# A hybrid decoder block on eight cores: PSUM sums for dilations 1 and 4, half of the W1 casts beside attention, and another order of the first loads

### Which function is being tuned?

```python
def rms_norm(x, g):
    y = x * lax.rsqrt(jnp.mean(x * x, axis=-1, keepdims=True) + EPS)
    return y * g

def chunked_spatial_gating(u, z, ln_g, ln_b, w_s, b_s):
    u = jax.nn.gelu(u)
    z = layer_norm(jax.nn.gelu(z), ln_g, ln_b)
    zc = z.reshape(B, S // CHUNK, CHUNK, G, C)
    mixed = jnp.einsum('gts,bnsgc->bntgc', w_s * causal, zc) + b_s.T[...]
    return u * mixed.reshape(B, S, G, C)

def dilated_window_attention(q, k, v, slopes, window, dilation):
    # per residue class: 128-query blocks over [previous, current] key block
    scores = jnp.einsum('brhnqd,brhnkd->brhnqk', qs, kb) + alibi
    p = jnp.exp(scores - m)                 # m: row maximum
    l = jnp.sum(p, axis=-1)
    o = jnp.einsum('brhnqk,brhnkd->brhnqd', p, vb) / l
    return o, m + jnp.log(l)

def reference(...):
    proj = rms_norm(h, norm1_g) @ w_in      # q, k, v (12 heads), u, z
    outs, lses = zip(*[dilated_window_attention(q, k, v, slopes, w, d)
                       for w, d in ((128, 1), (512, 4), (2048, 16))])
    attn = sum(softmax(lses) * outs)
    gmlp = chunked_spatial_gating(u, z, ...)
    mixed = concatenate([rms_norm(attn, attn_out_g), rms_norm(gmlp, gmlp_out_g)])
    h = h + mixed @ w_out
    h = h + jnp.square(jax.nn.relu(rms_norm(h, norm2_g) @ w_ff1)) @ w_ff2
    return rms_norm(h, final_norm_g)
```

### Which lines change?

1. The slots of dilations 1 and 4 are interleaved: slots 4t and 4t+1 are dilation 1, 4t+2 and 4t+3 dilation 4, of the same quarter t of the tokens. Dilation 4 now takes four residues of one block instead of four blocks of one residue. The four units of a quarter sum in PSUM, banks 4 and 5 (one per head), and DVE copies the two banks to `acc` once, after the fourth. Dilation 16 keeps its 8 adds. `acc` gets 16 operations a pass instead of 24.
2. With four residues a unit of dilation 4 has four 128-column matmuls per head in QK and PV, where it had one of 256 and two of 128 columns.
3. `vaug` is loaded in five parts instead of three. The fetch of the denominators, the store and the broadcast of the reciprocals move from GpSimd's DMA queue to SP's, and `reciprocals` to slot 8 of the pass.
4. W1 groups 0 to 3 are cast DRAM to DRAM in passes 7 to 10 and loaded as bf16; groups 4 to 7 are cast into SBUF and stored as before.
5. At the start x tile 0 is loaded ahead of `g1`, `wuz` without waiting, six small constants later, `wkv` in smaller steps; the own v products begin in the third group (J = 2).

```diff
+V_PARTS = [(0, 0, 8, 5), (0, 8, 17, 13), (1, 0, 2, 7), (1, 2, 5, 15), (2, 0, 2, 23)]
...
-    OWN_SLOTS = [(1, 2), (1, 3)] + [(J, i) for J in (2, 4, 5, 7, 8, 10, 11) for i in range(4)]
+    OWN_SLOTS = [(2, 2), (2, 3)] + [(J, i) for J in (4, 5, 7, 8, 10, 11) for i in range(4)]
...
-            return OWN_V[64 * n // 30:64 * (n + 1) // 30]
+            return OWN_V[64 * n // 26:64 * (n + 1) // 26]
...
     def rdn_slot(P):
-        return 4 if P == 11 else 6
+        return 8
...
-    W1_N = {n: 16 * len([m for m in range(0 if n < 8 else 8, n + 1) if w1_buf(m) == w1_buf(n)]) for n in range(64)}
+    W1_CAST = (4, 5, 6, 7)
+    W1_N = {n: 16 * len([m for m in range(n + 1) if w1_buf(m) == w1_buf(n) and (m in W1_CAST) == (n in W1_CAST)]) for n in range(64)}
...
-        eng.wait_ge((W1c_in if n < 8 else W1_in)[w1_buf(n)], W1_N[n])
+        eng.wait_ge((W1c_in if n in W1_CAST else W1_in)[w1_buf(n)], W1_N[n])
...
             return [[(0, 16 + 4 * g + j) for j in range(4)] for g in range(4)]
         if d == 4:
-            return [[(r, 4 + j) for j in range(4)] for r in range(4)]
+            return [[(r, 4 + t) for r in range(4)] for t in range(4)]
         return [[(4 * g + j, 1) for j in range(4)] for g in range(4)]
...
         if r1 == r:
-            return [(r, b, 128, 0, 2, True, False), (r, b - 1, 0, 0, 1, False, True), (r, b1, 384, 1, 1, False, True)]
+            return [(r, b, 128, 0, 2, True, False), (r, b - 1, 0, 0, 1, False, False), (r, b1, 384, 1, 1, False, False)]
         return [(r, b - 1, 0, 0, 1, True, False), (r, b, 128, 0, 1, False, True),
                 (r1, b1 - 1, 256, 1, 1, True, False), (r1, b1, 384, 1, 1, False, True)]
+
+    def slot_unit(k):
+
+        if k >= 16:
+            return 2, k - 16
+        t, w = divmod(k, 4)
+        return w // 2, 2 * t + w % 2
+
+    SLOT_OF = {slot_unit(k): k for k in range(24)}
+    ACC_P = 16
+
+    def acc_count(P, k, hh):
+
+        return P * ACC_P + (2 * (k // 4) + hh + 1 if k < 16 else 8 + k - 16 + 1)
...
     def unit_ix(P, pi, u):
-        return P * 24 + pi * 8 + u
+        return P * 24 + SLOT_OF[(pi, u)]
...
-        def load_values(P, pi):
+        def load_values(P, part):
             s, p = divmod(P, 6)
+            pi, b0, b1, last_slot = V_PARTS[part]
             d = PATTERNS[pi]
             if P >= 1:
-                sp.wait_ge(pv_mm, 24 * (P - 1) + 8 * (pi + 1))
-            lo = s * 2048 + FIRST_BLOCK[d] * 128 * d
-            src = vs[p, lo:s * 2048 + 4096, :]
+                sp.wait_ge(pv_mm, 24 * (P - 1) + last_slot + 1)
+            lo = s * 2048 + (FIRST_BLOCK[d] + b0) * 128 * d
+            src = vs[p, lo:lo + (b1 - b0) * 128 * d, :]
             if d == 1:
-                sp.dma_start(out=vaug[pi][:], in_=src.rearrange("(b i) c -> i b c", i=128)).then_inc(va_in[pi], 16)
+                sp.dma_start(out=vaug[pi][:, b0:b1, :], in_=src.rearrange("(b i) c -> i b c", i=128)).then_inc(va_in[part], 16)
             else:
-                sp.dma_start(out=vaug[pi][:].rearrange("p (b r) c -> p b (r c)", r=d),
-                             in_=src.rearrange("(b i r) c -> i b (r c)", i=128, r=d)).then_inc(va_in[pi], 16)
+                sp.dma_start(out=vaug[pi][:, b0 * d:b1 * d, :].rearrange("p (b r) c -> p b (r c)", r=d),
+                             in_=src.rearrange("(b i r) c -> i b (r c)", i=128, r=d)).then_inc(va_in[part], 16)
+
+        def fetch_sums(Q):
+
+            sp.wait_ge(acc_done, (Q + 1) * ACC_P)
+            sp.dma_start(out=dn[0:64, :], in_=acc[Q % 2][64:65, 0, :].rearrange("o (x j) -> o x j", j=32)).then_inc(dn_in, 16)
+            sp.dma_start(out=dn[64:128, :], in_=acc[Q % 2][0:1, 1, :].rearrange("o (x j) -> o x j", j=32)).then_inc(dn_in, 16)
+
+        def store_reciprocals(Q):
+
+            sp.wait_ge(rdn_done, Q + 1)
+            if Q >= 1:
+                sp.wait_ge(rec_in, 32 * Q)
+            sp.dma_start(out=recs[:, :].rearrange("h (x j) -> (h x) j", j=32), in_=rdn[:]).then_inc(recs_out, 16)
+
+        def broadcast_reciprocals(Q):
+            sp.wait_ge(recs_out, 16 * (Q + 1))
+            if Q >= 1:
+                sp.wait_ge(attn_done, 8 * Q)
+            for hh in range(2):
+                sp.dma_start(out=rec[64 * hh:64 * hh + 64, :], in_=recs[hh:hh + 1, :].broadcast_to([64, 2048])).then_inc(rec_in, 16)
 
         def load_halo_keys(P):
...
 
+        load_x_tile(0)
         sp.dma_start(out=g1bc[:], in_=g1_d).then_inc(g1_in, 16)
-        for a in range(NXT):
+        for a in range(1, NXT):
             load_x_tile(a)
-        for i, (dst, src) in enumerate(((wsf, ws_d), (tri, tri_d), (lng, lng_d), (bb, lnb_d), (bsT, bs_d))):
-            sp.dma_start(out=dst[:], in_=src).then_inc(gconst_in[i], 16)
-        sp.dma_start(out=gcol[:], in_=gcol_d).then_inc(gcol_in, 16)
         due = []
         for J in range(13):
             for i in range(4):
                 n = J * 4 + i
                 if n + NXT < 48:
                     load_x_tile(n + NXT)
+                if n == 4:
+                    for q, (dst, src) in enumerate(((wsf, ws_d), (tri, tri_d), (lng, lng_d), (bb, lnb_d), (bsT, bs_d))):
+                        sp.dma_start(out=dst[:], in_=src).then_inc(gconst_in[q], 16)
+                    sp.dma_start(out=gcol[:], in_=gcol_d).then_inc(gcol_in, 16)
                 for k in due:
                     store_kv(k)
                 due = stores_after(J, i)
...
-        load_values(0, 2)
+        load_values(0, 4)
         store_gate(10)
 
-        for P in range(12):
-            if P >= 1 and P + 1 < 12:
-                load_values(P, 2)
-            if P + 1 < 12:
-                load_halo_keys(P + 1)
-            if P == 11:
-                load_values(P, 2)
-                break
+        for P in range(11):
+            if P >= 1:
+                fetch_sums(P - 1)
+                load_values(P, 4)
+            load_halo_keys(P + 1)
+            if P >= 2:
+                store_att(P - 2)
             if P == 7:
                 sp.wait_ge(att_out, 96)
                 sp.wait_ge(gst_out, 128)
@@ -636,18 +676,21 @@
                 load_wof(0)
                 load_wof(1)
             load_values(P + 1, 0)
+            load_values(P + 1, 2)
+            if P >= 1:
+                store_reciprocals(P - 1)
+                broadcast_reciprocals(P - 1)
             if P in (8, 9):
                 load_wof(3 * P - 22)
                 load_wof(3 * P - 21)
             load_values(P + 1, 1)
+            load_values(P + 1, 3)
             if P in (8, 9):
                 load_wof(3 * P - 20)
             if P == 10:
                 sp.wait_ge(wo_done, 8)
                 sp.dma_start(out=mixT[1][:], in_=mixs[1]).then_inc(mixT_in[1], 16)
             store_keys(P + 1)
-            if P >= 1:
-                store_att(P - 1)
 
         def store_w1(g):
...
@@ -687,15 +730,24 @@
         sp.wait_ge(fill_mm, FILL_IX[("pj", 11, 0, 3)] + 1)
         for blk in range(4):
             load_x(0, blk)
+        fetch_sums(10)
+        load_values(11, 4)
+        store_att(9)
         sp.dma_start(out=g2bc[:], in_=g2_d).then_inc(g2_in, 16)
-        store_w1(0)
-        store_w1(1)
+        sp.wait_ge(pv_mm, 264)
+        issue_w1(0, 0)
+        store_reciprocals(10)
+        issue_w1(0, 1)
+        broadcast_reciprocals(10)
         store_att(10)
-        store_w1(2)
-        store_w1(3)
+        issue_w1(0, 2)
+        issue_w1(0, 3)
         sp.wait_ge(pv_mm, 288)
+        fetch_sums(11)
         for blk in range(4):
             load_x(1, blk)
+        store_reciprocals(11)
+        broadcast_reciprocals(11)
         for g in range(4, 8):
             store_w1(g)
         store_att(11)
...
         gp.dma_start(out=ident[:], in_=ident_d).then_inc(ident_in, 16)
+        gp.dma_start(out=wuz[:], in_=w_uz).then_inc(wuz_in, 16)
         gp.memset(ones1[:], 1.0).then_inc(ones1_done, 1)
         gp.dma_start(out=hm[:], in_=hmask_d).then_inc(hm_in, 16)
         for b in range(3):
             gp.memset(vst[b][:, :, 64:128], 1.0).then_inc(vst_ones, 1)
-        gp.wait_ge(ss_done, 1)
-        gp.dma_start(out=wuz[:], in_=w_uz).then_inc(wuz_in, 16)
         gp.wait_ge(hm_in, 16)
         for b in range(3, 5):
             gp.tensor_copy(out=vst[b][:, :, 64:128], in_=hm[:, :].unsqueeze(1).broadcast_to([128, 6, 64])).then_inc(vst_ones, 1)
-        gp.wait_ge(ss_done, 3)
         for p in range(6):
+            gp.wait_ge(ss_done, 3 + p)
             gp.dma_start(out=wkv[:, 1, p], in_=w_qkv[p, :, 2]).then_inc(wv_in, 16)
         for p in range(6):
-            gp.wait_ge(ss_done, 6 + p)
+            gp.wait_ge(ss_done, 9 + p)
             gp.dma_start(out=wkv[:, 0, p], in_=w_qkv[p, :, 1]).then_inc(wk_in, 16)
         z_center(0)
...
         for P in range(12):
-            if P == 11:
-                gp.wait_ge(pv_mm, 264)
-                load_w1(0)
-                load_w1(1)
-            if P >= 1:
-                fetch_sums(P - 1)
-                store_reciprocals(P - 1)
```

(141 more changed lines are left out.)

### Where does the old version spend its time?

How to read it: one execution, slowest core, us unless ns; L and a number is a source line. 1 busy time by engine, 2 the same in 40 slices (tenths; PEclk the granted TensorE clock), 3 DMA queues, 4 the chain that set the end, 5 groups by cost and what they waited for, 6 DMA issues and landing times.

```text
span 1852.4 us, 33165 instructions; the slowest of 8 cores (1838.6 to 1852.4 us)
## 1 busy us (share of the span) xinstructions
PE 1707.6 (92%) x11460; PEld 890.3 (48%) x11460; DVE 840.5 (45%) x1122; ACT 773.7 (42%) x1361; POOL 600.8 (32%) x509
## 2 busy tenths in 40 slices
PE   3999999989899897477999999999999999999997
PEld 2555555655455554243444444444444444444443
DVE  3676653989789799562314024023041141230102
ACT  3766755867577686242213123123032131231311
POOL 2212222245434345153314224224133142341330
PEclk8999999999899899788999999999999999999999
DMA  9765647788989785848556444642653564435333
GB/s 233 185 191 166 176 119 185 184 187 197 214 191 226 191 229 169 217 103 210 177 185 237 153 164 162 227 165 86 239 186 122 182 227 165 168 145 206 133 128 114
DMA packets 146385, 330.70 MB, mean 179 GB/s; under 512 B 72672, under 2 KB 90528, under 8 KB 134064
## 3 DMA queue, kind: packets, MB, share of 16 engines
q1 hardware_dynamic: 135984, 283.54, 46.9%
q0 software_dynamic: 10240, 45.03, 13.8%
HBM read 306.16 MB, written 62.59 MB: 199 GB/s over the span
## 4 chain that ended last, share of the span: by engine, by line
PE 81%; DMA 8%; issue 4%; DVE 4%; POOL 1%; ACT 1%; SPq 0%; DVEq 0%; ACTq 0%; POOLq 0%
PE ps L1112 24%; PE ps L1036 23%; PE ps L955 7%; PE ps L997 6%; PE ps L1016 6%; PE ps L1079 5%; PE ps L930 3%; PE ps L1060 3%; PE ps L946 2%; DMA dn<-acc 2%; DMA vaug<-vs 2%; DMA xt<-x_own 1%; POOL att L788 1%; DMA h<-x_res 1%; DVE P L1472 1%
## 5 line engine op out<-in xcount | busy, mean ns | idle before, releaser
L1112 PE MATMUL ps<-W2b,aT 128*128 128x512 bf16 x2048 | 443.3, 379 | 0.0
L1036 PE MATMUL ps<-hn2T,W1b 128*128 128x512 bf16 x1984 | 441.7, 380 | 0.0
L812 POOL TENSOR_TENSOR aT<-rl 128x512 bf16<-128x512 f32 x256 | 274.7, 1083 | 482.0 <-ACT rl L1283 481.6
L1247 ACT ACTIVATE P<-ps 128x1024 bf16<-128x1024 f32 x288 | 279.6, 1023 | 154.5 <-PE ps L1060 154.2
L1112 PEld LDWEIGHTS ps<-W2b,aT 128*128 128x128 bf16 x2048 | 200.4, 98 | 241.6
L1036 PEld LDWEIGHTS ps<-hn2T,W1b 128*128 128x128 bf16 x1984 | 193.9, 98 | 232.8 <-issue 3.7
L1283 ACT ACTIVATE rl<-ps 128x512 f32<-128x512 f32 x256 | 151.7, 598 | 299.9 <-PE ps L1036 258.5
L1517 DVE TENSOR_TENSOR h<-h,ps 128x512 f32<-128x512 f32 x64 | 44.0, 688 | 508.9 <-PE ps L1112 508.9
L1472 DVE TENSOR_TENSOR P<-P,wt 128x1024 bf16<-128x1024 bf16 x288 | 242.4, 854 | 46.5 <-ACT P L1247 40.3
L997 PE MATMUL ps<-hnT,wqk 128*128 128x512 bf16 x768 | 217.7, 391 | 5.0 <-issue 5.0
L1079 PE MATMUL ps<-P,vaug 128*128 128x128 bf16 (+1 forms) x1920 | 180.9, 234 | 38.2 <-DVE acc L1499 21.4
(11 more groups left out here) (97 smaller groups left out, 1381.7 us busy)
## 6 DMA issues: line engine op xcount, KB each, us to landing
W2b<-w2s SPq DMA_DIRECT2D x128, 512.0 KB, 6.5
W1b<-w1s SPq DMA_DIRECT2D x56, 1024.0 KB, 8.8
vaug<-vs SPq DMA_DIRECT2D x12, 1536.0 KB, 10.6
xt<-x_own SPq DMA_DIRECT2D x32, 512.0 KB, 5.1
h<-x_res SPq DMA_DIRECT2D x32, 512.0 KB, 8.5
out<-ot SPq DMA_DIRECT2D x32, 512.0 KB, 5.4
vs<-vst SPq DMA_DIRECT2D x48, 288.0 KB, 2.8
rec<-recs POOLq DMA_DIRECT2D x24, 512.0 KB, 6.6
```

The source lines that it names most:

```text
L812: gp.tensor_tensor(out=aT[:, f, :], in0=rl[n % 2][:], in1=rl[n % 2][:], op=ALU.mult).then_inc(aT_done, 1)
L1036: m = pe.matmul(ps[:, bk, :], lhsT=W1b[w1_buf(n)][:, c, cc * 128:(cc + 1) * 128], rhs=hn2T[T % 2][:, c, :], start=c == 0, stop=c == 7)
L1112: m = pe.matmul(ps[:, blk, :], lhsT=aT[:, f, blk * 128:(blk + 1) * 128], rhs=W2b[n % NW2][:, cc, :], start=g == 0 and cc == 0, stop=g == 7 ...
L1247: act.activation(out=P2[U % 4][:], in_=ps[:, sA:sA + 2, :], func=AF.Exp).then_inc(exp_done, 1)
```

### What were the times without the change?

| | |
|---|---|
| time, median of 3 | 1861.21 us |
| the profiled execution | 1853.47 us, span 1852.4 us |
| PE busy, whole span | 1707.6 us (92%) |
| DVE / ACT / POOL busy | 840.5 / 773.7 / 600.8 us |
| 490 to 550 us: PE / DVE busy of 60 us, DMA share | 50.77 / 50.19, 0.87 |
| 550 to 610 us: PE / DVE busy of 60 us, DMA share | 55.35 / 53.66, 0.93 |
| 0 to 46 us: PE busy, granted clock, DMA share | 17.22 us, 0.89, 0.96 |
| 730 to 790 us: PE busy of 60 us, granted clock | 30.84 us, 0.83 |
| 850 to 900 us: PE busy of 50 us, granted clock | 36.49 us, 0.83 |
| 900 to 1100 us: PE busy | 200.0 us |

### Did it help?

The kernel now needs 1.6% more time.

The changed kernel took 1896.13 us (median of 4, 1892.05 to 1899.8) beside 1863.24 us for the kernel before in the same measurement. The ratio is 1.0165, with a 95% interval of 1.0137 to 1.0193: slower, by about 31 us. Some executions ran with a lower clock on half of the chip and are left out of every ratio, which leaves the third experiment a single execution.

What follows compares the result with a forecast made beforehand. In attention TensorE and DVE were nearly equally loaded, and TensorE would become the limit alone; the first stage was DMA-bound. Gains 30 + 5 + 15 + 8 + 4 - 4 = 58 us gave 1803 us, range 1772 to 1838 us.

Steps and rivals of the forecast that it cites:

- the rival: SP's queue stops at reciprocals' waits, W1 casts load DMA; values 5 us late in ten passes: about 1875 us; slower 0.04.
- The PSUM sums give back about 30 us of 36 us of waits, and 5 us of clock: Attention passes: fewer DVE adds return about 30 us of TensorE's accumulation waits, and 5 us from fewer low-clock stretches.
- x tiles of pass 11 come earlier: 15 us; the last denominators: 8 us: Pass 11: earlier W1 casts and x loads return about 15 us, earlier fetch of its denominators some 8 us.
- The first stage returns 4 us: First stage, bound by DMA bandwidth: the new load order returns some 4 us of 13.2 us for first x tiles.
- 192 more matmuls each in QK and PV cost 4 us: Attention's QK and PV: 192 more matmuls each, with the same columns, cost about 4 us together, as an estimate.

Runs made afterwards that it cites:

- the third experiment: The changed kernel with the first-stage loads, weights' loads and own v product slots of the kernel before; its one execution took 1879.95 us.

### Why was the prediction wrong?

The forecast was 1803 us, faster by 58 us; the kernel became 1.0165 times as long (1896.13 beside 1863.24 us).

**The main cause.** The fetch of the softmax denominators, the store of their reciprocals and the broadcast were moved from GpSimd's queue into SP's in-order list. In the list the store of att stands ahead of two value loads, these ahead of the reciprocals' store, and that ahead of the broadcast, while the scaling on GpSimd that makes att needs the broadcast of the turn before. This is a loop: two value-load issues (5 us), a 16 KB store that lands in 15.57 us, a broadcast of 6.93 us and a scaling of 12 us, 41.2 us a turn on core 6 where TensorE could do a pass in 33 to 35 us. The list also holds back the loads behind these waits, which is where pass 8 lost its time. With those transfers back on GpSimd's queue alone, the ratio fell from 1.0165 to 1.0068 and the mean span of the cores by 26.9 of the 36.7 us lost. With them left on SP but the att store moved behind the reciprocals' store (and, in pass 7, the load of mixT and two of the output weights behind the broadcast), the ratio was 1.0008. Put into the kernel before by themselves, they made it 1.0341 times as long. The sum of the forecast had no term for this move; it stood only in the rival.

**Why pass 8.** It took 67.0 us instead of 39.6 us on the mean core, the largest part of the loss. TensorE's waits in it rose from 7.2 to 27.3 us: 12.6 us of them for values (0.7 us before) and 8.3 us for ScalarE (none before), while the waits for the copies and adds were 5.1 us (5.9 us before). Most of the rest goes with the clock: 0.81 was granted instead of 0.92 in this pass, and TensorE's busy time rose from 33.7 to 39.6 us. Core 6 shows both late loads. Value loads were issued only at 624.17 us, since SP waited 15.38 us for att's store to land ahead of a load of mixT, and TensorE then waited 10.0 us. ScalarE waited 14.3 us for the output weights, whose load stood in SP's list behind the broadcast and left at 688.90 us. The W1 casts of these passes add to it: without them the pass took 50.3 us, and with them but the denominators on GpSimd 47.4 us. How much each would cost with the other absent is not separated further.

**"The PSUM sums give back about 30 us of 36 us of waits, and 5 us of clock."** This step failed even without the new loop. The sums alone in the kernel before gave a ratio of 1.0009 (0.998 to 1.0038), and TensorE's waits for the accumulations fell only from 39.9 to 34.6 us on the mean of the cores (on core 0, whose 36 us the forecast used, they were 37.1 us instead of 35.7 us). The mean granted clock was 0.977 both times, so the 5 us of clock didn't come either. I had averaged DVE's work over the pass. The relief of 65 us is real, but it falls into slots 0 to 15. These took 24.05 us instead of 24.53 us, and TensorE was busy for 22.6 of them before already, so there was little to win in them. Slots 16 to 23 still need 0.854 + 0.679 = 1.53 us of DVE each, and took 13.14 us instead of 13.28 us. Passes 0 to 7 gained 4.9 us together, and pass 11 lost 3.5 us, where the wait for the copies rose from 0.8 to 5.3 us.

**"x tiles of pass 11 come earlier: 15 us; the last denominators: 8 us."** The direction was right and the size too large: pass 11 got shorter by 9.7 us and all that follows by 3.9 us, 13.6 us instead of 23 us. The waits that the forecast priced did go: in pass 11 TensorE's wait for the residual h fell from 18.6 us to nearly nothing, and after it from 11.8 to 5.0 us (means of the cores). What the sum left out are the waits that came in their place: 7.6 us more for the copies in pass 11 (4.5 us more with the PSUM sums alone), and 3.4 us more for the normalised h after it. With the W1 casts put back into pass 11 it took 85.4 us again, since the wait for the normalised h in it rose from 10.0 to 20.5 us, so the shorter pass 11 comes from moving the casts. It was paid for in pass 8.

**"The first stage returns 4 us."** Wrong sign: attention started 6.8 us later (317.4 instead of 310.6 us), and with the old loads it started at 309.9 us again. I had seen that the first 46 us are bound by the DMA (share 0.96, after the change 0.97), but not drawn the likely consequence: loading wuz earlier takes the same bandwidth from the x tiles. This fits the trace of core 0, where TensorE's first group of transposes started at 10.23 us instead of 12.85 us, but the second at 18.96 us instead of 14.18 us. No run moved wuz alone, so its share isn't shown.

**"192 more matmuls each in QK and PV cost 4 us."** The 4 us had no row behind them. With the sums alone these matmuls kept TensorE busy for 284.3 us instead of 277.2 us, 7.1 us more, nearly all of it in PV; its whole busy time rose by 0.7 us only. The term was small, as forecast, and its effect on the time can't be told from nothing.

**The rival.** I named SP's list stopping at the waits for the reciprocals, and gave a slower kernel a chance of 0.04. The price I put on it, 5 us in ten passes, I took from nowhere in the trace, and it doesn't give the time that I named: 1803 + 50 = 1853 us would still have been faster, not 1875 us. The rows that would have priced it were at hand: in the kernel before the dilation-4 values landed in 16.5 us, the broadcast in 6.6 us, and 8 scalings took 1.58 us each. With the small store landing behind such a load that is 16.5 + 6.6 + 12.7 = 35.8 us, nearly the 37.8 us of a pass, before any issuing or waiting.

The Trainium skill, "DMA: Bandwidth & Descriptors", section "Issuing engines are not separate DMA queues", says that DMAs share the same 16 engines whoever issues them, and that issuing from several engines saves only issue time. For total bandwidth no run here speaks against it, but for one small transfer's latency the measurement decides otherwise. The reciprocals' store landed in a median of 13.5 us on SP's queue and 3.4 us on GpSimd's (core 6). As means of all cores it took 11.7 us, 4.2 us of them the issue itself, and 3.6 us with 0.6 us of issue, so 7.5 and 3.0 us remain when the issue is taken off. The section "Queues, rings and completion order" of the same page says that on each DMA engine descriptors are consumed in the order of their ring and that the engine takes turns between the queues' rings. The two landings agree with it: on SP's queue the store stood behind value loads, on GpSimd's it did not.

### What carries over to other kernels?

Before transfers move to another engine's queue, write down that queue's list for one turn of the loop with every wait, and look for a cycle: add up issue, landing, and the work on other engines until the next wait of the list, and compare the sum with the turn. Keep small transfers that others wait for off the queue that carries the bulk loads, or put the wait for a late result as far down the list as its users allow. Then look at what else stands behind each wait, even if it comes once, like the weights that pass 8 needed. When an engine's work is cut, ask in which slots: only relief in the slots where it sets the pace counts, and no more than the time for which the next busiest engine stands still there.

### What did the runs show of the hardware?

The same 16 KB store landed in 13.5 us (median, core 6) from SP's queue and 3.4 us from GpSimd's, with the same value loads running; in the kernel before it landed in 6.0 us from GpSimd's. On SP's queue the issue itself, which is part of the 13.5 us, was held up: issuing the reciprocals' store took up to 16.9 us (core 2), where the shortest took 0.3 us. From GpSimd's queue it took 0.6 us each time. I had not expected either, nor that moving one 512 KB store past two loads and one small store in each turn of a list, with three loads moved once, is worth 1.6% of the whole kernel.
